# Output weight by units, late loads ahead of the sub-keys, one more warming product: a hybrid decoder layer on eight cores

## The chip, the cores and the metric

The kernel runs on the 8 cores of one Trainium2 chip, one program on all of them. The metric is device time in microseconds (us) of the slowest core, as the median of several runs. Each core has a TensorE (PE, products; PEld is its weight load), a VectorE (DVE), a ScalarE (ACT), a GpSimd (POOL) and a SyncE (SP), and 16 DMA engines. SP only issues DMAs here, one after the other, and waits for semaphores between them. TensorE's clock is granted by the chip at one of two levels, 1.2 and 2.4 GHz, and the profile gives the granted clock of each stretch as a share of full speed (1.00 or 0.50, or a mean of both).

## The reference

One decoder layer on 512 tokens of width 1024: two token mixers side by side, their gated sum through an output weight, a normalisation, a mixture of 16384 experts chosen by product keys, and a second normalisation.

```python
def mixer_sublayer(x, w_in, ..., w_br_fox, w_br_gla, w_o):
    proj = x @ w_in
    ...
    fox = fox_attention(...)
    gla = rms_norm(gla_attention(...), gla_norm_g) * jax.nn.silu(gog)
    merged = jax.nn.sigmoid(zf) * (fox @ w_br_fox) + jax.nn.sigmoid(zg) * (gla @ w_br_gla)
    return merged @ w_o

def peer_sublayer(x, wq, subkeys, u_tab, v_tab):
    q = (xt @ wq).reshape(T, 8, 2, 128)
    s = jnp.einsum('thpc,hpnc->thpn', q, subkeys)
    top_s, top_i = lax.top_k(s, 16)
    ...                                  # 16 of the 256 pairs of each head, softmax of their scores
    act = jax.nn.gelu(jnp.einsum('cd,chkd->chk', xc, u_tab[idx]))
    return jnp.einsum('chk,chkd->cd', act * gate, v_tab[idx])

x = layer_norm(ALPHA * x + mixer_sublayer(x, ...), ln1_g, ln1_b)
x = layer_norm(ALPHA * x + peer_sublayer(x, ...), ln2_g, ln2_b)
```

Each core computes 64 rows of the output (its own tokens) and, for them, the keys and values of all 512.

## The kernel before

**Pieces and units.** The weights come as 104 pieces of 128x1024 floats (512 KB: 512 rows, one half of the inner dimension, by 256 columns). `ORDER` lists the chunks of 256 columns in the order of their use, and `pieces()` makes two pieces of each, half 0 and half 1. TensorE walks `PIECE_ORDER` from front to back; SP loads the same order, each piece into a slot of SBUF that an earlier piece or a tile has left. A unit is what is complete at one time: for the output weight `w_o` (chunks `wo0` to `wo3`) one chunk each. Two weights are in `BY_HALVES`: of them all four first halves are used before the first of the second halves. For `wo` the order before is therefore wo0 to wo3 with half 0, then wo0 to wo3 with half 1, and its units are complete with the fifth, sixth, seventh and last of its eight pieces.

**What is done behind a piece.** The table `BEHIND` names, for a chunk, the steps that each engine does after it. DVE and ACT go through the same chunks as TensorE: behind a chunk first `evacuate()` for the units that end there, then the steps of the table. `wo_fold0` to `wo_fold3` add the two partial sums of an output unit to the residual: ACT copies the odd half out of PSUM (L621), DVE adds `ALPHA * x_own` and the even half (L1288), adds the odd half (L1292), and takes statistics of the 256 columns (L1294). At `wo_fold0` ACT also loads its table for the square root (L736).

**The first normalisation** (`x10`): DVE joins the statistics (L1314), ACT takes the root (L739), DVE scales the rows (L1300), TensorE turns them (L1031), ACT and DVE apply gain and bias in the turned form (L743, L1306). Ahead of the turning TensorE does three products that nobody reads (`WARMING`, L1026). Then come the query weight `wq` (L883), its turned queries (L892), the first group's scores against the sub-keys (L1060), and DVE's search for the best keys. With the first expert's number GpSimd issues the first gather (L548): 128 rows of 8 KB from the expert table, for two times 64 tokens. There are 64 of them, 14 tiles deep (the last four in two parts); DVE multiplies each gathered tile with the rows (L1443), TensorE adds the weighted second halves (L1117).

**The late loads.** `XN` (the core's own rows, 256 KB) and `ln_cols` (gain and bias of the first normalisation, 8 KB) take the place of tiles used up earlier, as do the sub-keys `sk` (1 MB). SP issues them behind a piece of `wq`:

```python
if n == 2 * AT["wq", 1] + 1:
    sp.wait_ge(S["piece_used"], KV_END)
    sp.wait_ge(S["pv_full"], PAIRS)
    sp.dma_start(sk[:, :, :], subkeys).then_inc(S["sk_loaded"], 16)
    for dst, src in ((XN[:, :], x_own), (ln_cols[:, :, :], ln1_cols)):
        sp.dma_start(dst, src).then_inc(S["late_loaded"], 16)
```

`KV_END` is the last piece of keys and values (used at the end of L848); `pv_full` at `PAIRS` is the last pair of the attention's values (L1003), which comes a little after. L425 is the second wait, L426 the sub-keys, L428 the two others. `wo_fold` on DVE waits for both of `late_loaded`.

**The beginning.** TensorE first does `START_WARMING` products of a tile of ones (L1067; in the profile a float32 product of 512 columns stands as two records), then the first pieces with rounded parts of `x` (L833), as the parts arrive.

Of the kernel before, what the change touches and what calls it, by code (L numbers as in the profile page):

```python
# [50 lines left out]
AT = {chunk: n for n, chunk in enumerate(ORDER)}  # L51


BY_HALVES = ("bf", "wo")


def fox_head(i, e):
# [4 lines left out]
def pieces():  # L62
    order = []
    for name, i in ORDER:
        if name not in BY_HALVES:
            order += [(name, i, 0), (name, i, 1)]
# [18 lines left out]
}  # L85
GLA_TURN_BEFORE = 4
# [103 lines left out]


ROUTE_BEFORE = {1: 2, 3: 3}
START_WARMING, WARMING = 3, 3
X1_BANK = (7, 5)


# [16 lines left out]
def decoder_layer(nc, xT, x_rows, x_own, key_bias, w_pieces, w_small, b_fgate, w_g2, b_g2, gla_g, ln1_cols, subkeys,  # L213
# [5 lines left out]
    with ExitStack() as ctx:  # L219
        ctx.enter_context(nc.allow_non_contiguous_dma(reason="small parameter loads"))  # L220

        def sem(name):
            return ctx.enter_context(nc.semaphore(name))
# [3 lines left out]
        def at(name, shape, dt, kb):  # L227
            size = 2 if dt == BF16 else 4
            for n in shape[1:]:
                size *= n  # L230
            start = origin + int(kb * KB)
            assert start + size <= 229344, (name, start + size)
            return nc.alloc_sbuf_tensor_at(name, shape, dt, offset=start)
# [77 lines left out]
        ln_cols = at("ln_gain_bias_cols", [P, 2, KD], F32, 206.21875)  # L311
# [3 lines left out]
        XN = at("x_own_rows", [OWN, D], F32, 36)  # L315
# [49 lines left out]
        S = {name: sem(name) for name in names}  # L365
# [49 lines left out]
        @block.sync  # L415
        def _(sp):
            def after(n):

                if n == 2 * AT["fv", 0] + 1:
                    sp.wait_ge(S["lo_made"], ROWS_END)  # L420
                    sp.dma_start(RRAW[:, :, :], x_rows.rearrange("(b p) d -> p b d", p=P)).then_inc(S["rows_loaded"], 16)
                if n == 2 * AT["wq", 1] + 1:

                    sp.wait_ge(S["piece_used"], KV_END)
                    sp.wait_ge(S["pv_full"], PAIRS)  # L425
                    sp.dma_start(sk[:, :, :], subkeys).then_inc(S["sk_loaded"], 16)  # L426
                    for dst, src in ((XN[:, :], x_own), (ln_cols[:, :, :], ln1_cols)):
                        sp.dma_start(dst, src).then_inc(S["late_loaded"], 16)  # L428
                if n == PIECES - 1:

                    sp.wait_ge(S["piece_used"], max(m for m in range(PIECES) if SLOT_KB[PLACE[m]] in (0, 4)) + 1)
                    for j, src in enumerate((ln2_g, ln2_b)):
                        sp.dma_start(ln2_rows[:, j, :], src).then_inc(S["ln2_loaded"], 16)

            def load_x(part):
                k = slice(2 * part, 2 * part + 2)
                sp.dma_start(XRAW[:, k, :], xT.rearrange("(k p) t -> p k t", p=P)[:, k, :]).then_inc(x_loaded[part], 16)

            def load_first(half):

                sp.dma_start(XRAW[:, half, :], xT[half * P:(half + 1) * P, :]
                             ).then_inc(x_loaded[0] if half else S["x_first"], 16)

            for half in range(2):
                load_first(half)
            for n in range(1, PIECES):

                if n == 1:
                    load_x(1)
                    load_x(2)  # L450
                elif n == 2:
                    load_x(3)

                    sp.dma_start(w_misc[:, :, :], w_small).then_inc(S["params_loaded"], 16)
                    sp.dma_start(bf_col[:, :], b_fgate).then_inc(S["params_loaded"], 16)
                    sp.dma_start(bg_col[:, :], b_g2).then_inc(S["params_loaded"], 16)
                    sp.dma_start(wg2[:, :], w_g2).then_inc(S["params_loaded"], 16)
                    sp.dma_start(kbias[:, :], key_bias.to_broadcast([FOX_HEADS, T])).then_inc(S["kbias_loaded"], 16)
                before = BEFORE[n]
                if before in PART_OF:  # L460

                    sp.wait_ge(S["lo_made"], PART_OF[before] + 1)
                elif before is not None:
                    sp.wait_ge(S["piece_used"], before + 1)
                elif SLOTS[PLACE[n]][2] == "decay":

                    sp.wait_ge(S["decay_made"], 2 * GLA_HEADS)
                elif SLOTS[PLACE[n]][2] == "q_turned":

                    sp.wait_ge(S["bq_made"], 1)  # L470
                elif SLOTS[PLACE[n]][2] == "squares_read":

                    sp.wait_ge(S["sq_made"], GLA_HEADS)
                elif SLOTS[PLACE[n]][2] == "gla_turned":

                    sp.wait_ge(S["gt_full"], 1)
                elif SLOTS[PLACE[n]][2] == "gv_used":
                    sp.wait_ge(S["piece_used"], GV_END)
                elif SLOTS[PLACE[n]][2] == "bg_used":
                    sp.wait_ge(S["piece_used"], BG_END)  # L480
                elif SLOTS[PLACE[n]][2] == "zf_used":
                    sp.wait_ge(S["piece_used"], ZF_END)
                elif SLOTS[PLACE[n]][2] == "zf_folded":
                    sp.wait_ge(S["fold_done"], len(FOLD))
                elif SLOTS[PLACE[n]][2] == "scored":
                    sp.wait_ge(S["s_full"], PAIRS)
                elif SLOTS[PLACE[n]][2] == "kv_near_end":
                    sp.wait_ge(S["piece_used"], KV_NEAR_END)
                elif SLOTS[PLACE[n]][2] == "kv_used":
                    sp.wait_ge(S["piece_used"], KV_END)  # L490
                sp.dma_start(raw[PLACE[n]][:, :], w_pieces[n, :, :]).then_inc(raw_loaded[PLACE[n]], 16)
                after(n)
            sp.wait_ge(S["y_made"], 1)
            sp.dma_start(out[:, 0:HALF], Y[0:OWN, :]).then_inc(S["y_stored"], 16)
            sp.wait_ge(S["y_stored"], 32)
# [1042 lines left out]
```

## Time and profile before

| | |
|---|---|
| runs | 450.6, 451.5, 452.55 us; median 451.5 |
| the profiled execution | 448.35 us, of which the span of the slowest core 446.6 us |
| spans of the cores | 440.0 to 446.6 us |
| PE, DVE, ACT, POOL busy | 75%, 48%, 26%, 18% of the span |
| bytes | 130.2 MB by DMA, 292 GB/s over the span |
| gathers | 67.1 MB of these, by GpSimd's queue |

The span runs from the first to the last instruction of a core. Up to about 220 us the stages are the projections and the two mixers, where TensorE is busy nearly all the time; from about 235 us on the gathers fill the DMA engines. A busy TensorE at half clock counts as busy too, so the granted clock has to be read beside it. Core 7 is the one that the page shows.

### The profile page before, as it was taken

The page shows a single profiled execution, that of the slowest core. Times are in us where ns is not written, and L with a number is a line of the kernel's source. Part 1 is how long each engine was busy: PE and PEld are TensorE (multiplying, and loading weights), DVE is VectorE, ACT ScalarE, POOL GpSimd, SP SyncE. Part 2 cuts the span into 40 slices and gives each one's busy share as a digit, 9 for nine tenths or more (in the row PEclk, how much of TensorE's full clock was granted, in tenths as well). Part 3 has the DMA queues.
Part 4 walks back from the last instruction along what each step waited for, and adds up shares of the span by engine and source line. Part 5 has one row for each costly group of instructions (what it writes and reads, how often), then busy time and mean ns, then how long its engine had stood idle before and what let it go on. Part 6 is the DMA issues. An engine that isn't in the chain of part 4 may idle for free.

```text
span 446.6 us, 5840 instructions; the slowest of 8 cores (440.0 to 446.6 us)
## 1 busy us (share of the span) xinstructions
PE 335.9 (75%) x2280; PEld 213.0 (48%) x2280; DVE 214.1 (48%) x490; ACT 115.6 (26%) x205; POOL 81.2 (18%) x99
## 2 busy tenths in 40 slices
PE   7999999999999999999887285264753444545443
PEld 3776788977887697697464241011211111111110
DVE  2625596231522432312535099999744444434462
ACT  3628741324723645302231032111000000000001
POOL 5000000000000000000007402172852343434100
PEclk9999999999999999999989566685965686686768
DMA  6999568882799999399978999999999999999992
GB/s 186 344 336 307 169 204 229 275 287 98 201 334 340 340 314 340 118 275 338 319 268 236 332 343 340 345 316 343 337 340 339 340 342 343 318 340 332 347 317 91
DMA packets 28991, 130.23 MB, mean 292 GB/s; under 512 B 3586, under 2 KB 3906, under 8 KB 21156
## 3 DMA queue, kind: packets, MB, share of 16 engines
q0 software_dynamic: 9792, 67.11, 44.6%
q1 hardware_dynamic: 17412, 59.89, 41.3%
q10 hardware_dynamic: 1760, 2.85, 2.8%
q8 instruction: 18, 0.29, 0.3%
q14 instruction: 9, 0.07, 0.1%
HBM read 129.55 MB, written 0.29 MB: 291 GB/s over the span
## 4 chain that ended last, share of the span: by engine, by line
PE 49%; DMA 28%; DVE 11%; issue 5%; another core or an unknown queue 3%; POOL 1%; ACT 1%; SPq 1%; POOLq 0%; DVEq 0%; ACTq 0%
DMA gathered<-in_uv_tab,expert 17%; PE bank L816 12%; PE bank L867 11%; PE bank L848 10%; DMA gathered<-in_uv_tab,row_of_u_and_v 6%; PE bank L1117 3%; PE bank L883 3%; PE bank L960 3%; DMA piece_raw<-in_w_pieces 3%; DMA ln_gain_bias_cols<-in_ln_cols 2%; DVE u_products L1443 2%; PE bank L833 1%; PE bank L985 1%; PE bank L892 1%
## 5 line engine op out<-in xcount | busy, mean ns | idle before, releaser
L1117 PE MATMUL bank<-gathered,select 128*64 128x512 f32 x256 | 84.4, 821 | 86.9 <-DVE select L1454 86.7
L548 POOL DMA_INDIRECT gathered<-in_uv_tab,expert x60 | 66.2, 1104 | 321.2 <-DVE expert L1384 225.4
L1443 DVE CUSTOM_DVE_ANT_0 u_products<-gathered,x_rows 128x1024 f32<-128x1024 f32 x64 | 77.0, 1225 | 59.6 <-DMA gathered<-in_uv_tab,expert 58.2
L1117 PEld LDWEIGHTS bank<-gathered,select 128*64 128x64 f32 x256 | 23.0, 188 | 149.0 <-DVE select L1454 100.9
L1130 DVE TENSOR_TENSOR piece_lo<-piece_raw,piece_hi 128x1024 fp32r<-128x1024 f32 x19 | 22.7, 1222 | 38.1 <-ACT piece_hi L569 38.1
L784 ACT ACTIVATE coefficients<-u_dots 128x4 f32<-128x4 f32 x16 | 3.3, 205 | 141.7 <-DVE u_dots L1443 141.7
L848 PE MATMUL bank<-piece_hi,xT_hi 128*128 128x256 f32 x128 | 36.6, 286 | 0.0
L848 PE MATMUL bank<-piece_lo,xT_hi 128*128 128x256 f32 x128 | 36.2, 283 | 0.0
L848 PE MATMUL bank<-piece_hi,xT_lo 128*128 128x256 f32 x128 | 36.2, 283 | 0.0
L867 PE MATMUL bank<-piece_raw,x_ownT 128*64 128x256 f32 x288 | 33.1, 381 | 0.0
L816 PE MATMUL bank<-xT_hi,piece_hi 128*128 128x512 f32 x80 | 31.8, 397 | 0.0
L816 PE MATMUL bank<-xT_lo,piece_hi 128*128 128x512 f32 x80 | 31.2, 390 | 0.0
L816 PE MATMUL bank<-xT_hi,piece_lo 128*128 128x512 f32 x80 | 31.2, 389 | 0.0
L848 PEld LDWEIGHTS bank<-piece_hi,xT_hi 128*128 128x128 f32 x128 | 24.5, 192 | 1.5 <-issue 1.2
L867 PEld LDWEIGHTS bank<-piece_raw,x_ownT 128*64 128x64 f32 x288 | 19.8, 137 | 10.6 <-issue 1.4
L569 ACT ACTIVATE piece_hi<-piece_raw 128x1024 fp32r<-128x1024 f32 x19 | 19.8, 1056 | 19.1 <-DMA piece_raw<-in_w_pieces 18.8
L848 PEld LDWEIGHTS bank<-piece_hi,xT_lo 128*128 128x128 f32 x128 | 24.5, 192 | 0.0
L848 PEld LDWEIGHTS bank<-piece_lo,xT_hi 128*128 128x128 f32 x128 | 24.5, 192 | 0.0
L883 PE MATMUL bank<-piece_raw,x1T 128*64 128x256 f32 x128 | 18.1, 441 | 0.2 <-ACT x1T L743 0.2
L816 PEld LDWEIGHTS bank<-xT_hi,piece_hi 128*128 128x128 f32 x80 | 15.0, 188 | 5.1 <-issue 1.1
L816 PEld LDWEIGHTS bank<-xT_hi,piece_lo 128*128 128x128 f32 x80 | 15.0, 188 | 3.2
L816 PEld LDWEIGHTS bank<-xT_lo,piece_hi 128*128 128x128 f32 x80 | 15.0, 188 | 3.0
(252 smaller groups left out, 456.3 us busy)
## 6 DMA issues: line engine op xcount, KB each, us to landing
piece_raw<-in_w_pieces SPq DMA_DIRECT2D x103, 512.0 KB, 12.9
x_rows_raw<-in_x_rows SPq DMA_DIRECT2D x1, 2048.0 KB, 19.5
c_rows<-c_scratch ACTq DMA_DIRECT2D x16, 128.0 KB, 9.1
xT_raw<-in_xT SPq DMA_DIRECT2D x3, 512.0 KB, 10.4
subkeysT<-in_subkeys SPq DMA_DIRECT2D x1, 1024.0 KB, 10.1
gathered<-in_uv_tab,expert POOLq DMA_INDIRECT x60, 26.8
xT_raw<-in_xT SPq DMA_DIRECT2D x2, 256.0 KB, 7.1
piece_raw<-in_w_pieces ACTq DMA_DIRECT2D x2, 256.0 KB, 7.3
```

The costliest lines, as they stand in the source:

```text
L548: pool.indirect_dma_start(out=tiles[n % TILES][:, :], out_offset=None, in_=uv_tab, in_offset=bass.IndirectOffsetOnAxis(ap=place, axis=0)). ...
L569: act.activation(hi[j % SPLIT][:, :], raw[PLACE[n]][:, :], ACT.Copy).then_inc(S["hi_made"], 1)
L816: mm = pe.matmul(bank[:, :], w[s][:, c], x[:, k, :], start=(k == 0 and part == 0), stop=(k == KD - 1 and part == 2))
L833: mm = pe.matmul(bank[:, :], w[s][:, kk * COLS + blk * P:kk * COLS + (blk + 1) * P], x[:, k, :], start=(k == 0 and part == 0), stop=(k == ...
L848: mm = pe.matmul(bank[:, t2 * COLS:(t2 + 1) * COLS], x[:, k, t], w[s][:, c], start=(k == 0 and part == 0), stop=(k == KD - 1 and part == 2))
L867: mm = pe.matmul(bank[e * OWN:(e + 1) * OWN, place:place + COLS], stand, raw[PLACE[n]][:, c], start=begins and kk < 2, stop=k >= KD - 2, s ...
L883: mm = pe.matmul(bank[e * OWN:(e + 1) * OWN, 0:COLS], X1T[:, k, :], raw[PLACE[n]][:, c], start=k < 2, stop=k >= KD - 2)
L892: mm = pe.matmul(bank[r, place:place + moving.shape[-1]], stand[:, r], moving, start=start, stop=stop, skip_group_check=skip_group_check)
L960: mm = pe.matmul(bank[:, j % 2 * COLS:(j % 2 + 1) * COLS], r[:, kb, j * P:(j + 1) * P], a[:, kb, :], start=(kb == 0 and part == 0), stop=( ...
L1117: mm = pe.matmul(PS[0][half * OWN:(half + 1) * OWN, :], sel[b % 2][:, k - first, :], tiles[n % TILES][:, D + half * HALF:D + (half + 1) * ...
L1130: dve.tensor_tensor(lo[j % SPLIT][:, :], raw[PLACE[n]][:, :], hi[j % SPLIT][:, :].bitcast(F32), ALU.subtract).then_inc(S["lo_made"], 1)
L1443: dve.tensor_tensor_reduce(out=u_junk[n % 2][:, :], in0=tiles[n % TILES][:, 0:D], in1=X1[:, :], scale=1.0, scalar=0.0, op0=ALU.mult, op1=A ...
```

## The change

Three edits. `wo` leaves `BY_HALVES`, so its pieces are used unit by unit (wo0 half 0, wo0 half 1, wo1 half 0, ...), and the four `wo_fold` steps stand behind their own chunk in `BEHIND`. SP issues `x_own` and `ln_cols` between the two waits, ahead of the sub-keys, which stay behind the second wait. `START_WARMING` goes from 3 to 4.

```diff
--- before.py
+++ after.py
@@ -51,7 +51,7 @@
 AT = {chunk: n for n, chunk in enumerate(ORDER)}
 
 
-BY_HALVES = ("bf", "wo")
+BY_HALVES = ("bf",)
 
 
 def fox_head(i, e):
@@ -80,7 +80,7 @@
     "zg1": "values2 values3", "zf1": "gla_turn0", "zg2": "scores4 scores5 exp4 exp5", "zg3": "gates1",
     "fv2": "probs4 probs5", "zf2": "values4 values5", "zf3": "gates2", "bg0": "scores6 scores7 exp6 exp7",
     "fv3": "probs6 probs7", "bf0": "values6 values7", "bf3": "merged_turn0 merged_turn1",
-    "wo2": "wo_fold0 wo_fold1", "wo3": "wo_fold2 wo_fold3 x10", "wq1": "peer_scores0 x1_rows0",
+    "wo0": "wo_fold0", "wo1": "wo_fold1", "wo2": "wo_fold2", "wo3": "wo_fold3 x10", "wq1": "peer_scores0 x1_rows0",
     "wq6": "peer_scores1 peer_scores2", "wq7": "peer_scores3",
 }
 GLA_TURN_BEFORE = 4
@@ -190,7 +190,7 @@
 
 
 ROUTE_BEFORE = {1: 2, 3: 3}
-START_WARMING, WARMING = 3, 3
+START_WARMING, WARMING = 4, 3
 X1_BANK = (7, 5)
 
 
@@ -422,10 +422,10 @@
                 if n == 2 * AT["wq", 1] + 1:
 
                     sp.wait_ge(S["piece_used"], KV_END)
+                    for dst, src in ((XN[:, :], x_own), (ln_cols[:, :, :], ln1_cols)):
+                        sp.dma_start(dst, src).then_inc(S["late_loaded"], 16)
                     sp.wait_ge(S["pv_full"], PAIRS)
                     sp.dma_start(sk[:, :, :], subkeys).then_inc(S["sk_loaded"], 16)
-                    for dst, src in ((XN[:, :], x_own), (ln_cols[:, :, :], ln1_cols)):
-                        sp.dma_start(dst, src).then_inc(S["late_loaded"], 16)
                 if n == PIECES - 1:
 
                     sp.wait_ge(S["piece_used"], max(m for m in range(PIECES) if SLOT_KB[PLACE[m]] in (0, 4)) + 1)
```

TensorE at the output weight, from the last turned rows to the warming ahead of the first normalisation. `mergedT` is the turned sum of both mixers, `bank` numbers are those of PSUM; a row is the four products of one piece.

```order
 L892 MATMUL bank5<-fold_155,fox_rows_gated_66 64x64 x8
 L867 MATMUL bank3<-piece_raw16_94,mergedT_176 64x256 x4
-L867 MATMUL bank0<-piece_raw30_108,mergedT_176 64x256 x4
-L867 MATMUL bank1<-piece_raw31_109,mergedT_176 64x256 x4
-L867 MATMUL bank2<-piece_raw32_110,mergedT_176 64x256 x4
-L867 MATMUL bank3<-piece_raw33_111,mergedT_176 64x256 x4
-L867 MATMUL bank0<-piece_raw35_113,mergedT_176 64x256 x4
-L867 MATMUL bank1<-piece_raw36_114,mergedT_176 64x256 x4
+L867 MATMUL bank3<-piece_raw30_108,mergedT_176 64x256 x4
+L867 MATMUL bank0<-piece_raw31_109,mergedT_176 64x256 x4
+L867 MATMUL bank0<-piece_raw32_110,mergedT_176 64x256 x4
+L867 MATMUL bank1<-piece_raw33_111,mergedT_176 64x256 x4
+L867 MATMUL bank1<-piece_raw35_113,mergedT_176 64x256 x4
+L867 MATMUL bank2<-piece_raw36_114,mergedT_176 64x256 x4
 L867 MATMUL bank2<-piece_raw18_96,mergedT_176 64x256 x4
 L1026 MATMUL bank6<-fox_rows_gated_66,fold_155 128x512 x3
```

Slots and banks are the same; each unit's two pieces now stand together, so that bank 3 (unit 0) is complete with the second piece instead of the fifth, bank 0 with the fourth, bank 1 with the sixth. The last row of the output weight stands where it stood.

ScalarE at the same place: the copies of the odd halves and the table load of the square root.

```order
 L732 ACTIVATE mergedT_176<-bank5 128x256
 L621 ACTIVATE w_o_odd_rows_70<-bank3 64x256
-L621 ACTIVATE w_o_odd_rows_70<-bank0 64x256
 L736 ACT_TABLE_LOAD
 L736 ACTIVATE spare_173<-one_col_162 128x1
+L621 ACTIVATE w_o_odd_rows_70<-bank0 64x256
 L621 ACTIVATE w_o_odd_rows_70<-bank1 64x256
 L621 ACTIVATE w_o_odd_rows_70<-bank2 64x256
```

The table load now stands behind the first copy instead of the second.

SyncE's queue around the late loads.

```order
 L491 DMA piece_raw27_105<-in_w_pieces 128x1024
-L426 DMA subkeysT_187<-in_subkeys 128x2048
-L428 DMA x_own_rows_177<-in_x_own 64x1024
-L428 DMA ln_gain_bias_cols_175<-in_ln1_cols 128x16
+L426 DMA x_own_rows_177<-in_x_own 64x1024
+L426 DMA ln_gain_bias_cols_175<-in_ln1_cols 128x16
+L428 DMA subkeysT_187<-in_subkeys 128x2048
 L491 DMA piece_raw28_106<-in_w_pieces 128x1024
```

The two small loads stand ahead of the sub-keys, and with them ahead of the wait for `pv_full`. DVE's and GpSimd's orders are unchanged; TensorE's has besides this the one more product of ones at the beginning.

## Rows read from the trace of the kernel before

**Rows 1.** The page's 40 slices of 11.2 us: DMA share in tenths.

```profile
DMA  6999568882799999399978999999999999999992
```

**Rows 2.** Stretches of core 7: us, busy by engine (x), PEclk, DMA share, GB/s.

```profile
10.00:13.00 3.00, 3.00 (x9) 2.32 (x8) 2.33 (x4) 1.70 (x4) 0.00 (x0) 0.51 0.89 294
225.00:228.00 3.00, 3.00 (x16) 1.66 (x14) 0.00 (x0) 0.38 (x1) 0.00 (x0) 0.51 1.01 320
234.00:235.00 1.00, 1.00 (x12) 0.67 (x10) 0.93 (x9) 0.21 (x1) 0.79 (x1) 1.00 0.00 0
```

**Rows 3.** Timeline of core 7 (start, us, engine, line, op): first gather, a stop.

```profile
234.21 1.09 POOL L548 DMA_INDIRECT gathered<-in_uv_tab,expert  x1 [225.36 <-DVE expert L1384]
...
252.42 0.38 ACT L626 ACTIVATE peer_q_rows<-bank 128x256 f32<-128x256 f32 x1 [12.17 <-remote]
```

**Rows 4.** Timeline of core 7, output weight to first normalisation.

```profile
211.44 7.08 PE L867 MATMUL bank<-piece_raw,mergedT 128*64 128x256 f32 x64
211.66 0.39 ACT L732 ACTIVATE mergedT<-bank 128x256 f32<-128x256 f32 x1 [0.55 <-PE bank L892]
...
216.36 0.41 DVE L1288 SCALAR_TENSOR_TENSOR h<-x_own_rows,bank 64x256 f32<-64x256 f32 x1 [5.87 <-DMA ln_gain_bias_cols<-in_ln_cols]
...
217.24 1.28 ACT L736 ACT_TABLE_LOAD   x1
...
218.45 2.84 PE L1026 MATMUL bank<-fox_rows_gated,fold 128*128 128x512 f32 x6
...
220.05 0.39 DVE L1288 SCALAR_TENSOR_TENSOR h<-x_own_rows,bank 64x256 f32<-64x256 f32 x1
...
222.78 0.91 PE L1031 MATMUL bank<-ident,x_rows 64*128 64x64 f32 x8 [1.49 <-DVE x_rows L1300]
```

**Rows 5.** The stretch from 225 to 228 us on core 1.

```profile
225.00:228.00 3.00, 2.53 (x35) 1.85 (x31) 0.00 (x0) 0.77 (x2) 0.00 (x0) 1.00 0.98 296
```

**Rows 6.** The same place on core 0: output weight and first fold.

```profile
209.88 7.08 PE L867 MATMUL bank<-piece_raw,mergedT 128*64 128x256 f32 x64
...
214.49 0.41 DVE L1288 SCALAR_TENSOR_TENSOR h<-x_own_rows,bank 64x256 f32<-64x256 f32 x1 [5.56 <-PE bank L867]
```

**Rows 7.** Core 3: turning of the normalised rows, first gather.

```profile
221.04 0.91 PE L1031 MATMUL bank<-ident,x_rows 64*128 64x64 f32 x8 [1.34 <-DVE x_rows L1300]
...
230.87 1.09 POOL L548 DMA_INDIRECT gathered<-in_uv_tab,expert  x1 [221.49 <-DVE expert L1384]
```

**Rows 8.** Waits of SyncE's queue: us in total, times, longest.

```profile
SPq L425 <- PE bank L1003: 10.0, 1, 10.0
```

**Rows 9.** Timeline of core 7 around the late loads.

```profile
200.72 1.03 PE L995 MATMUL bank<-ident,probs 128*128 128x128 f32 x8
...
204.67 0.33 SPq L426 DMA_DIRECT2D subkeysT<-in_subkeys  x1
```

**Rows 10.** DMA issues, 190 to 222 us, core 7: KB, median us to landing.

```profile
ln_gain_bias_cols<-in_ln_cols SPq DMA_DIRECT2D x1, 8.0 KB, 10.7
```

**Rows 11.** Timeline of core 7's beginning, [idle before <-releaser] in brackets.

```profile
1.39 5.17 PE L1067 MATMUL bank<-ones 128*128 128x512 f32 x6 [1.39 <-POOL one_col L504]
...
8.44 0.73 PE L833 MATMUL bank<-xT_hi,piece_hi 128*128 128x512 f32 x2 [1.89 <-ACT piece_hi L585]
```

**Rows 12.** Chain of waits, core 7, beginning: start, us, what.

```profile
2.73 11.71 DMA piece_raw<-in_w_pieces
```

**Rows 13.** Timeline of core 6, where the data come soonest.

```profile
6.87 0.93 PE L833 MATMUL bank<-xT_hi,piece_hi 128*128 128x512 f32 x2
...
13.77 0.74 PE L833 MATMUL bank<-xT_hi,piece_hi 128*128 128x512 f32 x2 [0.89 <-ACT piece_hi L569]
```

**Rows 14.** Spans of two of the eight cores and their mean granted clock.

```profile
core 1: 445.2 us, clock 0.840
...
core 7: 446.6 us, clock 0.855
```

**Rows 15.** GpSimd's timeline on core 7: the fifteenth gather.

```profile
274.91 0.94 POOL L548 DMA_INDIRECT gathered<-in_uv_tab,expert  x1 [20.11 <-PE bank L1117]
```

## The prediction

> **What bounds the kernel now.** I read the stretches first, then the waits, then the timelines of single places. From the 23rd slice on, after about 246 us, the DMA share stands at nine tenths or more until the last slice [rows 1]: the gathers fill the DMA engines, and the end comes when their bytes are through. What can be gained there is an earlier first gather. Just ahead of it the DMA engines stand empty, with no byte between 234 and 235 us on core 7 [rows 2], although its first gather was issued at 234.21 [rows 3]: the stream of weights is done and the gathers wait for their first index. So time saved on the chain from the output weight to the first index should be time saved at the end, as long as that hole lasts. Up to there TensorE sets the pace, and what it loses to a slow clock or to waiting stays lost.
>
> The place of the change is that chain. On core 7 the output weight begins at 211.44 and its last product goes over to the warming at 218.45; yet the turning of the normalised rows (L1031) begins only at 222.78, after TensorE has idled 1.49 us for DVE [rows 4]. DVE is late because all four folds come in one row: the first waits for `ln_cols` until 216.36, the last begins at 220.05. After the turning the reader is to see a granted clock of 0.51 on core 7 [rows 2], the lower level of 1.2 GHz, and 1.00, 2.4 GHz, on core 1 [rows 5]; the same stretch reads between 0.51 and 0.87 on five cores (0, 2, 5, 6, 7) and 1.00 on three (1, 3, 4).
>
> **The change, part by part.** All sums are made against the profiled execution, 448.35 us with a span of 446.6. The runs' median, 451.5, lies 3.15 above it; I take the difference that I work out off the median.
>
> *Units one by one.* Eight pieces take 218.45 - 211.44 = 7.01 us, 0.876 each [rows 4]. On core 0, where nothing else delayed it, the first fold began 214.49 - 209.88 = 4.61 us after the first product [rows 6]: five pieces (4.38) and 0.23 for the result to be seen. With each unit's pieces together, the folds can begin at 1.98, 3.73, 5.49 and 7.24 us. One fold takes (220.05 - 216.36) / 3 = 1.23 us, less than the 1.75 between units, so they no longer queue, and only the last stays behind TensorE. It begins 7.24 us after the first product instead of 8.61 on core 7: **1.37 us**. On the cores where `ln_cols` came in time the first fold started at 4.61 and the others queued behind it: the last at 8.30 by three folds of 1.23, or at 8.46 by the idle of 1.34 on such a core [rows 7], 0.15 less than core 7's. I take the idle, which is measured: **1.22 us**. From the last fold to the turning 222.78 - 220.05 = 2.73 us remain, so the turning begins at 9.97. TensorE's warming ends at 221.29, 9.85 after the first product, just out of the way.
>
> Two new waits stand on this path. The second piece now needs the second half of the turned sum at 0.88 us; ACT's copy of it runs from 211.66 for 0.39, to 0.61 [rows 4]: no cost, with 0.27 of cover; if the copy were late, every unit behind it would be late by as much. ACT's table load of 1.28 [rows 4] now stands between the first and the second copy, and the second copy can begin at 3.73; the load, begun at about 2.4, ends by then: nothing.
>
> *The late loads.* SP stood 10.0 us before `pv_full` [rows 8] and issued the sub-keys at 204.67. The key and value pieces were used up when L995 began, at 200.72 [rows 9]. The two loads are now issued there. If `ln_cols` again takes 10.7 us [rows 10], it lands at about 212.1; the first unit is complete at 213.4, and the last fold would be late only if the first began after 211.44 + 7.24 - 3 x 1.23 = 215.0. At the old place it landed at 216.36 and would now cost 1.4 us, so this edit is what makes the first one whole on core 7; its own part is in the 1.37. The sub-keys keep their wait and are issued when they were; before, they had landed by 216.36 at the latest, when the load queued behind them had, and their use is some 12 us later. The pieces behind them in SP's queue come a little sooner. Nothing.
>
> *The slow clock.* From the turning to the first gather core 3, at full clock, takes 230.87 - 221.04 = 9.83 us [rows 7], core 7 234.21 - 222.78 = 11.43 [rows 3]: **1.60 us** lie in the clock. The clock falls after TensorE has waited for DVE. With the turning at 9.97 and the warming's end at 9.85 this idle shrinks from 1.49 or 1.34 to 0.1 or 0.2. The bounds are 0 (it falls all the same) and 1.60; I take 1.60, since what preceded the fall is almost gone, and it did not fall on three cores with all of the idle. The Trainium skill, in "TensorE: Matmul & The Clock Gate", section "Why this matters for your kernels", speaks against this term: it warns only of idle gaps longer than any in these rows, so that closing this one would give nothing, and by it the sum would lack the 1.60. The trace so far is against the rule, with half clock behind idles of 1.49 and 1.89 us.
>
> *The fourth product.* Three take 5.17 us [rows 11], so one takes 1.72 at most. On core 7 it fits into the idle of 1.89 that follows, after which the granted clock between 10 and 13 us was 0.51 [rows 2]. But the chain of this stretch is the second piece, on its way until 14.44 [rows 12], and products done sooner only wait for it: I take 0 on core 7, between a gain of 1.5 (those 3 us at full clock) and a loss of 1.7. On core 6, where the first real product followed the warming without a gap, it delays the start, but there TensorE waits 0.89 for the second piece later on [rows 13]: at most 0.8 lost, on a core that is not the last.
>
> **Sum.** Core 7: 446.6 - 1.37 - 1.60 = 443.6. Core 1, which kept its clock, 445.2 [rows 14] - 1.22 = 444.0. The slowest core goes from 446.6 to 444.0: 2.6 us, 448.9 from the median, a gain of 0.58%. A measurement of this kernel can tell about 0.5%, 2.26 us, from no change.
>
> **Rivals.** *The clock falls all the same.* The turning is eight short products and TensorE then waits again for the first columns of the turned rows, so there is still little work at that place. Then core 7 keeps 1.37 alone: 445.2, with core 1 at 444.0; 1.4 us, 450.1. The Trainium skill's rule above ends at the same time.
>
> *The gathers do not follow.* The weights' own stream ends late enough, or the gathers' rate varies enough between the cores, that an earlier index brings no earlier end. From the first gather core 7 took 446.6 - 234.21 = 212.4 us and core 3, whose span is 440.0, 209.1, so the length is not rigid. For it speaks that the DMA engines are full on either side of the hole; against it the hole itself. It would give 0 to 0.5 us: 451.3. That the early loads do nothing because they queue behind weights falls under this, with 215.0 as the point from which it costs.
>
> *Slower: TensorE's stop grows.* On core 7 TensorE stops in the turned queries while the gathers run, and ACT waits 12.17 us for something that the profile does not name [rows 3]. It is hidden because fourteen gathers are queued; the fifteenth was issued at 274.91 [rows 15], 40.7 us after the first. Fourteen gathers are 14.7 MB of 67.1, at the span's mean 292 GB/s 50 us: up to 9.6 us of cover, and little at a higher rate. One more product moves all later instructions of TensorE by a place; if the stop comes twice, 12.17 less some 5 of cover less the gain of 2.6 are about 4.6 us lost: 456. It decides once the fifteenth gather comes more than about 50 us after the first.
>
> **How the numbers follow.** My forecast 0.52, the clock 0.25, the gathers 0.13, the stop 0.10. The likeliest time is 448.9; its own range is 447.3 to 450.0, the upper part of it within 0.5%, the lower for cores that also gain at the start. Faster by over 0.5% (449.24 or less) holds most of the forecast and a little of the clock's case, 0.48; slower 0.10, the stop; the same 0.42. The range leaves out the stop and the far end of the gain: 447.0 to 451.7.
>
> **What would show it.** In the profile after: the four first operations of the folds at about 2.0, 3.7, 5.5 and 7.2 us behind the output weight's first product; idle before L1031 under 0.4; granted clock 1.00 after the turning on all cores; about 9.8 us from L1031 to the first gather everywhere, and that gather near 231 on the slowest core; the two loads issued near 201. The forecast is wrong if the clock falls there again, if the hole before the gathers closes before the gain is used up, or if the spans do not follow the first gather.

## The result and the profile after

The changed kernel takes 448.84 us (median of 7 runs, 447.98 to 466.95) against 451.5 of the kernel before (7 runs): ratio 0.9945, interval 0.9922 to 0.9969, faster by 0.55%. A second comparison, set 2 of the experiments below, gave 446.11 against 448.37 us: 0.9947, interval 0.993 to 0.9964. The medians in us count every execution; the ratios and the mean spans below leave out those in which one die was disturbed.

The profiled execution took 448.76 us; its slowest core is core 2. First the page's slices, TensorE's granted clock and DMA's share, in tenths:

```profile
PEclk9999999999999999999999586576976676866768
DMA  7999568882899999399989999999999999999991
```

Against [rows 1], the hole, which stood in the twenty-first and twenty-second slices (7 and 8 tenths), is down to an 8 in the twenty-first, and the slices behind it are full as before. The place of the change is read in the timeline of core 2 (start, us, engine, line, operation, and in brackets the idle time before it and what ended it):

```profile
200.45 0.58 SPq L426 DMA_DIRECT2D x_own_rows<-in_x_own  x1
201.07 0.58 SPq L426 DMA_DIRECT2D ln_gain_bias_cols<-in_ln_cols  x1
...
204.15 0.33 SPq L428 DMA_DIRECT2D subkeysT<-in_subkeys  x1
...
210.98 7.08 PE L867 MATMUL bank<-piece_raw,mergedT 128*64 128x256 f32 x64
...
213.00 0.41 DVE L1288 SCALAR_TENSOR_TENSOR h<-x_own_rows,bank 64x256 f32<-64x256 f32 x1 [2.97 <-PE bank L867]
214.72 0.41 DVE L1288 SCALAR_TENSOR_TENSOR h<-x_own_rows,bank 64x256 f32<-64x256 f32 x1 [0.41 <-PE bank L867]
...
216.45 0.41 DVE L1288 SCALAR_TENSOR_TENSOR h<-x_own_rows,bank 64x256 f32<-64x256 f32 x1 [0.38 <-PE bank L867]
...
217.99 2.84 PE L1026 MATMUL bank<-fox_rows_gated,fold 128*128 128x512 f32 x6
...
218.18 0.41 DVE L1288 SCALAR_TENSOR_TENSOR h<-x_own_rows,bank 64x256 f32<-64x256 f32 x1 [0.41 <-PE bank L867]
...
220.93 0.91 PE L1031 MATMUL bank<-ident,x_rows 64*128 64x64 f32 x8
...
230.76 1.09 POOL L548 DMA_INDIRECT gathered<-in_uv_tab,expert  x1 [222.36 <-DVE expert L1384]
```

Against [rows 4, 6] the folds no longer come in one row: they start 2.02, 3.74, 5.47 and 7.20 us behind the first product, each when its unit is complete, with DVE idle in between. The turning comes 9.95 us behind that product (11.19 before on cores 0 to 6, 11.34 on core 7), its row has no idle time before it, and the first gather comes 9.83 us after it. It is so on all eight cores; only the first fold of core 4 is later (2.41), which costs nothing. The clock behind the turning, in stretches of core 2 and then of core 7 (busy time by engine, granted clock, DMA share, GB/s):

```profile
222.50:225.00 2.50, 2.50 (x26) 2.22 (x25) 0.49 (x2) 0.66 (x2) 0.00 (x0) 1.00 1.03 336
225.00:228.00 3.00, 2.04 (x31) 1.37 (x30) 0.00 (x0) 0.77 (x2) 0.00 (x0) 1.00 1.00 341
```

```profile
225.00:228.00 3.00, 2.05 (x29) 1.40 (x27) 0.07 (x1) 0.77 (x2) 0.00 (x0) 1.00 0.96 336
...
230.00:231.00 1.00, 1.00 (x14) 0.64 (x12) 0.93 (x8) 0.28 (x1) 0.73 (x1) 1.00 0.00 0
231.00:232.00 1.00, 1.00 (x12) 0.69 (x10) 0.95 (x8) 0.39 (x1) 0.37 (x1) 1.00 0.00 0
```

The reader is to see 1.00, the 2.4 GHz level, where core 7 had 0.51 [rows 2]; all eight cores read 1.00 here. The second fence shows the hole ahead of the gathers, still empty on core 7 at 230 to 232.

One thing does not fit at first sight: the slowest span is 447.0, not less than before's 446.6 [rows 14], and core 2 takes 447.0 - 230.76 = 216.2 us from the first gather to the end where core 7 took 212.4. The kernel before was profiled at 448.35 us, 3.15 below the median of the runs beside it, and the kernel after 0.08 below its own. In sets 2 and 3 below the kernel before had medians of 448.37 and 448.93. So the two profiled spans are not of like executions; the ratios are taken within one comparison, and the trace of before was taken again (experiment 4).

### The profile page after: what moved, and what is told of

It is laid out like the page before. It is cut to its first block, busy times and chain, and to the rows that moved or that the text cites. A ratio compares the mean times of both kernels' runs of the same rounds, so it can differ in the third digit from the quotient of the medians.

```text
span 447.0 us, 5843 instructions; the slowest of 8 cores (443.0 to 447.0 us)
## 1 busy us (share of the span) xinstructions
PE 333.9 (75%) x2282; PEld 211.9 (47%) x2282; DVE 214.5 (48%) x490; ACT 116.0 (26%) x205; POOL 78.4 (18%) x99
## 4 chain that ended last, share of the span: by engine, by line
PE 52%; DMA 27%; DVE 8%; issue 6%; another core or an unknown queue 3%; ACT 1%; POOL 1%; SPq 1%; POOLq 0%; DVEq 0%; ACTq 0%
DMA gathered<-in_uv_tab,expert 18%; PE bank L867 14%; PE bank L816 12%; PE bank L848 10%; DMA gathered<-in_uv_tab,row_of_u_and_v 6%; PE bank L1117 4%; DMA xT_raw<-in_xT 3%; PE bank L960 3%; PE bank L883 2%; DVE u_products L1443 2%; PE bank L892 1%; PE bank L833 1%; PE bank L985 1%; PE bank L1003 1%
## 5 line engine op out<-in xcount | busy, mean ns | idle before, releaser
L1117 PE MATMUL bank<-gathered,select 128*64 128x512 f32 x256 | 87.3, 847 | 89.1 <-DVE select L1454 89.1
L548 POOL DMA_INDIRECT gathered<-in_uv_tab,expert x60 | 65.0, 1083 | 320.9 <-DVE expert L1384 222.4
L883 PE MATMUL bank<-piece_raw,x1T 128*64 128x256 f32 x128 | 16.1, 402 | 0.2 <-ACT x1T L743 0.2
```

What stands on the lines that cost most here:

```text
L548: pool.indirect_dma_start(out=tiles[n % TILES][:, :], out_offset=None, in_=uv_tab, in_offset=bass.IndirectOffsetOnAxis(ap=place, axis=0)). ...
L883: mm = pe.matmul(bank[e * OWN:(e + 1) * OWN, 0:COLS], X1T[:, k, :], raw[PLACE[n]][:, c], start=k < 2, stop=k >= KD - 2)
L1117: mm = pe.matmul(PS[0][half * OWN:(half + 1) * OWN, :], sel[b % 2][:, k - first, :], tiles[n % TILES][:, D + half * HALF:D + (half + 1) * ...
```

## The experiments

Twelve kernels were run in three sets of four, each set beside runs of the kernel before on the same chip; the twelfth is the kernel before itself, run for its trace. Besides the ratio, which rests on the slowest core, the **mean span** is given: the spans of the eight cores averaged over the executions that count, less the same for the kernel before in that set (446.62, 444.25 and 444.46 us); the figure behind ± is one standard error of that difference, from the scatter of the executions.

| kernel | set | us | ratio, interval | mean span |
|---|---|---|---|---|
| units alone | 1 | 450.47 | 0.9979 [0.9964, 0.9993] | -1.43 ± 0.24 |
| loads alone | 1 | 451.99 | 1.0003 [0.9987, 1.0018] | +0.12 ± 0.24 |
| fourth product alone | 1 | 450.86 | 0.9989 [0.9971, 1.0007] | +0.11 ± 0.33 |
| before, idle filled | 1 | 451.41 | 0.9992 [0.9973, 1.0012] | -0.41 ± 0.20 |
| after, again | 2 | 446.11 | 0.9947 [0.993, 0.9964] | -1.99 ± 0.15 |
| after, three at the start | 2 | 447.12 | 0.996 [0.9941, 0.9979] | -1.76 ± 0.15 |
| after, idle brought back | 2 | 447.68 | 0.9984 [0.9963, 1.0006] | -0.81 ± 0.26 |
| after, turning 4 us later | 2 | 452.56 | 1.0052 [1.0027, 1.0077] | +2.36 ± 0.29 |
| after, halves again | 3 | 447.82 | 0.9981 [0.9961, 1.0002] | -0.64 ± 0.18 |
| before, idle filled, again | 3 | 447.75 | 0.9984 [0.9969, 0.9998] | -0.65 ± 0.15 |
| units alone, again | 3 | 446.66 | 0.9966 [0.9946, 0.9986] | -2.01 ± 0.12 |

The rivals were those of the prediction: the clock falls all the same, or an earlier first gather brings no earlier end.

**1. One part at a time.** The changed kernel with the loads at their old place and three products at the start:

```diff
-START_WARMING, WARMING = 4, 3
+START_WARMING, WARMING = 3, 3
...
-                    for dst, src in ((XN[:, :], x_own), (ln_cols[:, :, :], ln1_cols)):
-                        sp.dma_start(dst, src).then_inc(S["late_loaded"], 16)
                     sp.wait_ge(S["pv_full"], PAIRS)
                     sp.dma_start(sk[:, :, :], subkeys).then_inc(S["sk_loaded"], 16)
+                    for dst, src in ((XN[:, :], x_own), (ln_cols[:, :, :], ln1_cols)):
+                        sp.dma_start(dst, src).then_inc(S["late_loaded"], 16)
```

> The output weight unit by unit, with the late loads at their old place and three warming products. My theory (the loads are what makes the units worth something): ln_cols lands some 4.9 us after the output weight's first product, as at 216.36 on core 7 before, so the folds still queue behind it, 1.23 us each, and the last begins at about 8.4 to 8.6; the turning (L1031) stays at about 11.2 to 11.3 behind the first product, the clock falls after the idle as before on several cores, time within 0.1% of before. Rival (the order of the pieces does it alone): folds at 2.0, 3.7, 5.5, 7.2, turning at 9.95, time 0.3 to 0.6% less.

The kernel before with the two loads moved, and with four products at the start:

> Only the late loads sooner. My theory: the first fold still waits for the fifth piece, 4.6 us after the first product, the last begins at 8.3 to 8.5, the turning at 11.2; the wait of the first fold for ln_cols is gone on every core; time within 0.1% of before. Rival (the loads alone pay, by what they free in SP's queue): the first gather comes 0.5 us or more sooner against the output weight's first product, and the time falls by 0.2% or more.

> Only the fourth warming product at the beginning. My theory: the granted clock between 8.4 and 13 us is 1.00 on nearly all cores, and still the start of L913 follows the landing of the second piece, so that the output weight's first product is moved by 0 to 0.8 us on the cores that had fallen; time within 0.2% of before. Rival (a good part of the gain is here): the slowest cores gain 0.8 us or more at L913 and the time falls by 0.2% or more. Rival (it harms): the first real product is put off on cores whose data come early and L913 with it, time 0.1 to 0.3% more.

And the kernel before with one more warming product ahead of the turning, which fills the idle time and leaves the order as it was:

```diff
-START_WARMING, WARMING = 3, 3
+START_WARMING, WARMING = 3, 4
```

> The kernel before with a fourth warming product ahead of the turning (0.85 us), which fills 0.85 of the idle of 1.34 and moves nothing else. My theory: the turning stays at 11.2 behind the output weight's first product, the granted clock from 225 to 228 us is 1.00 on all or nearly all cores, L1031 to first gather 9.8 us on these, 11.4 before on five of eight; time 0.2 to 0.35% less. Rival (the idle is not what lowers the clock): about five of eight cores still show 0.5 to 0.9 there, time the same.

Measured: units alone gained, 0.9979, more than its theory (within 0.1%) and less than its rival (0.3 to 0.6%); the other three are within 0.15% of no change with intervals that hold 1, so the idle-filled kernel missed the 0.2 to 0.35% of its theory. With the units alone the turning came 9.94 to 10.73 us behind the first product on cores 4 to 7, where the theory had 11.2 to 11.3: late norm columns cost a part of the units' gain there, not all of it. The traces say why filling the idle time showed little in this set. TensorE on cores 0 to 3 was granted less than its clock during the weights, here on core 2 of the run with the loads alone, in two long stretches, in three short ones, and at the warming and the turning:

```profile
100.00:140.00 40.00, 40.00 (x355) 32.20 (x354) 14.39 (x25) 19.15 (x39) 0.00 (x0) 0.95 0.77 249
140.00:180.00 40.00, 40.00 (x301) 32.15 (x300) 11.12 (x18) 18.02 (x26) 0.00 (x0) 0.95 0.99 313
...
120.00:122.00 2.00, 2.00 (x17) 2.00 (x17) 1.49 (x4) 1.94 (x2) 0.00 (x0) 0.81 1.03 297
128.00:130.00 2.00, 2.00 (x20) 1.35 (x22) 0.43 (x1) 1.58 (x3) 0.00 (x0) 1.00 1.00 348
218.00:220.00 2.00, 2.00 (x18) 1.22 (x16) 1.06 (x3) 0.53 (x2) 0.00 (x0) 0.81 1.02 391
...
221.83 3.44 PE L1026 MATMUL bank<-fox_rows_gated,fold 128*128 128x512 f32 x6
225.65 0.92 PE L1031 MATMUL bank<-ident,x_rows 64*128 64x64 f32 x8 [0.38 <-DVE x_rows L1300]
```

The long stretches read 1.00 in the profiles before and after. The 0.95 is a mean of 1.00 and 0.81, and 0.81 is neither of the two levels named at the start: the granted clock had a third value in this set, and what set it stays open. In this set's profiles these four cores reached the output weight 191.8 to 193.7 us behind the first product of the attention (L913), instead of 189.81; ten of the sixteen profiles of cores 4 to 7 were slowed too, to 191.4 or 191.5. On cores 0 to 3 the slower TensorE also came later to the end of its warming, three products in 3.44 us in place of 2.84, so that its idle time ahead of the turning was only 0.36 to 0.74 us there with the loads alone and with the fourth product alone, and the first gather came 9.82 to 9.85 us behind the turning. These cores, among which the slowest was in 30 of 34 executions of the kernel before, thus had nothing to win from a filled idle: with it their mean span changed by +0.05 ± 0.33 us, that of cores 4 to 7 by -0.86 ± 0.26. So the clock's part in the time had to be measured where TensorE kept its clock up to the output weight, as it did in sets 2 and 3.

**2. The change again, without its fourth product, and with the idle time back.**

> The changed kernel itself once more, beside the four that follow and on the chip that runs them. Theory (the three parts work together: units one by one need the loads early, and the clock is kept): ratio 0.994 to 0.996 again, below the 0.998 of the units alone. Rival (the parts only add up: units alone 0.9979, loads alone 1.0003, fourth product alone 0.9989): ratio 0.997, and the first result was partly luck of the chip. In the trace: folds at 2.0, 3.7, 5.5 and 7.2 us after the first product of the output weight on cores whose clock was whole up to there, and 9.8 us from the turning to the first gather on all cores.

> The changed kernel with three warming products at the beginning in place of four. Theory (the fourth product costs and gives nothing): the granted clock in 8.4 to 13 us falls again on some cores, to 0.63, but the first product of the attention (L913) starts at 19.6 to 22 us as before, and the ratio is that of the changed kernel within 0.1%. Rival (the half clock at the beginning costs what it loses): L913 starts up to 1 us later on the cores where it falls, and the ratio is 0.2% above that of the changed kernel.

> The changed kernel with one warming product before the turning in place of three, so that TensorE stands idle for about 1.7 us ahead of it, longer than in the kernel before (1.34 to 1.49 us). Theory (idle time ahead of the turning brings the half clock behind it): on several cores the granted clock falls to about 0.5 behind the turning and the time from the turning to the first gather is 11.4 us in place of 9.8; ratio 0.2 to 0.35% above that of the changed kernel. Rival (an idle stretch this short does nothing to the clock; what slowed it in the kernel before was something else): 9.8 us on all cores and the changed kernel's ratio within 0.1%.

The two last are the changed kernel with one number each:

```diff
-START_WARMING, WARMING = 4, 3
+START_WARMING, WARMING = 3, 3
...
-START_WARMING, WARMING = 4, 3
+START_WARMING, WARMING = 4, 1
```

The change repeated its ratio, 0.9947. Without the fourth product the clock in 8.4 to 13 us fell on two cores (0.50 on core 2, 0.65 on core 5), and the mean span lost 0.23 ± 0.17. That lies at the edge of the scatter, and the ratios, 0.13% apart, have intervals that overlap. The traces show nothing in the mean: the first product of the attention began at 20.61 us in the mean of the 48 cores profiled with four products, and at 20.61 on the 64 with three, and from there to the output weight every core of sets 2 and 3 took 189.8 us. On core 2 here it began at 23.19, later than the 19.6 to 22 that were expected.

With the idle time back the folds and the turning stayed at 7.2 and 9.95 us. Core 1, then core 0, of that run:

```profile
217.01 1.13 PE L1026 MATMUL bank<-fox_rows_gated,fold 128*128 128x512 f32 x2
219.95 0.91 PE L1031 MATMUL bank<-ident,x_rows 64*128 64x64 f32 x8 [1.81 <-DVE x_rows L1300]
231.46 1.09 POOL L548 DMA_INDIRECT gathered<-in_uv_tab,expert  x1 [221.54 <-DVE expert L1384]
222.50:225.00 2.50, 2.50 (x15) 2.29 (x13) 0.00 (x0) 0.38 (x1) 0.00 (x0) 0.50 1.00 359
```

```profile
220.87 0.91 PE L1031 MATMUL bank<-ident,x_rows 64*128 64x64 f32 x8 [1.81 <-DVE x_rows L1300]
230.70 1.09 POOL L548 DMA_INDIRECT gathered<-in_uv_tab,expert  x1 [221.56 <-DVE expert L1384]
222.50:225.00 2.50, 2.50 (x28) 2.25 (x27) 0.42 (x2) 0.61 (x2) 0.00 (x0) 1.00 0.98 336
```

The same 1.81 us of idle time, the 1.2 GHz level behind it on core 1 and 11.51 us to the first gather, 2.4 GHz on core 0 and 9.83 us. Cores 1, 3, 4 and 7 fell, the other four did not. The time rose by 0.9984 / 0.9947 = 1.0037, just over the 0.2 to 0.35% that were expected, the mean span by 1.18 ± 0.27 us; four of eight cores at 1.5 to 1.7 us are 0.8, where the four are those of the one profiled execution. The rival by which an idle stretch this short does nothing falls. The Trainium skill, "TensorE: Matmul & The Clock Gate", section "Why this matters for your kernels", warns only of longer idle gaps between bursts of products; here the trace does not agree, with a half clock behind 1.81 us here, and behind 1.34 in the kernel before (experiment 4).

**3. Does the end follow the first gather?** The changed kernel with eight warming products ahead of the turning:

```diff
-START_WARMING, WARMING = 4, 3
+START_WARMING, WARMING = 4, 8
```

> The changed kernel with eight warming products before the turning in place of three: the turning and the first gather come about 4 us later, with the clock kept. Theory (the end follows the first gather): the time grows by 3.5 to 4.5 us, ratio about 1.003 to 1.005 against the kernel before. Rival (the gathers do not follow, because another thing sets their start or their pace): the time grows by under 1.5 us, ratio below 0.998, and the stretch from the first gather to the end is 2.5 us or more shorter than in the changed kernel.

Core 1 of that run:

```profile
218.09 7.13 PE L1026 MATMUL bank<-fox_rows_gated,fold 128*128 128x512 f32 x16
225.16 0.71 PE L1031 MATMUL bank<-ident,x_rows 64*128 64x64 f32 x8
235.00 1.09 POOL L548 DMA_INDIRECT gathered<-in_uv_tab,expert  x1 [226.60 <-DVE expert L1384]
```

The turning came at 14.07 us in place of 9.95, 4.12 later, on every core; the first gather still 9.83 behind it. The mean span rose by 4.36 ± 0.30 us, from 1.99 below that of the kernel before to 2.36 above it, the ratio by 1.0052 / 0.9947, that is 4.7 us of 446.11. The stretch from the first gather to the end was 213.2 us in the mean of the eight cores, against 212.3 in the changed kernel, and so did not shrink. The rival's 1.5 us falls. What the delay adds can be seen as empty DMA time: the shares not used in the half-microsecond stretches from 224 to 242 us add up to 8.0 us a core (mean of eight) here, 4.3 in the changed kernel of the same set, and 5.8 and 5.7 in the two profiles of the kernel before (the empty stretch of [rows 2] is part of the first).

**4. The units and the clock, each alone, and before again.** The changed kernel with the halves back and the idle time filled:

```diff
-BY_HALVES = ("bf",)
+BY_HALVES = ("bf", "wo")
...
-    "wo0": "wo_fold0", "wo1": "wo_fold1", "wo2": "wo_fold2", "wo3": "wo_fold3 x10", "wq1": "peer_scores0 x1_rows0",
+    "wo2": "wo_fold0 wo_fold1", "wo3": "wo_fold2 wo_fold3 x10", "wq1": "peer_scores0 x1_rows0",
...
-START_WARMING, WARMING = 4, 3
+START_WARMING, WARMING = 4, 4
```

> The changed kernel with the output weight by halves again, and a fourth warming product before the turning so that TensorE does not stand idle there: early loads and whole clock stay, the units alone are undone. Theory (units bring the turning 1.24 us forward and the end follows): folds at 4.6, 5.9, 7.1 and 8.5 us, turning 11.2 us after the first product of the output weight, 9.8 us from there to the first gather on all cores, and the mean span of the eight cores 1.0 to 1.5 us above that of the changed kernel, that is 0.5 to 1.0 us below that of the kernel before; ratio 0.997 to 0.999. Rival (the clock alone carried the gain): mean span and ratio as in the changed kernel, 0.9947 within 0.001.

The idle-filled kernel and the units alone were run again:

> The kernel before with one more warming product before the turning, a second time, for the case that TensorE is not slowed in its long stretch ahead of the output weight. Theory (the clock behind the turning is worth 1.6 us on each core on which it falls, so in the mean 1.6 us times the share of such cores): first gather 9.8 us behind the turning on all cores, mean span 0.6 to 1.2 us below that of the kernel before, ratio 0.997 to 0.999. Rival (the gathers wait for something else on these cores): mean span and ratio as in the kernel before, within 0.1%.

> Units alone, with the loads at their old place and three warming products at the beginning, a second time, for the same reason. Theory (units need the early loads on cores where the norm columns land late): last fold at 7.2 to 8.7 us after the first product of the output weight, by core; mean span 0.3 to 0.8 us above that of the changed kernel without the fourth product, ratio 0.9965 to 0.998. Rival (the place of the loads is worth nothing): last fold at 7.2 on all cores and the ratio of the changed kernel, 0.9947 within 0.001.

> The kernel before itself, for its trace on the chip of these runs. Theory: some of the eight cores show the granted clock at about 0.5 behind the turning and 11.4 us from there to the first gather, the others 9.8; their number times 1.6 us, over eight, is what keeping the clock is worth in the mean span.

The kernel before, core 2 (of cores 2, 4 and 6 that fell; 11.52, 11.16 and 11.51 us from the turning to the first gather, 9.82 to 9.84 on the other five):

```profile
222.44 0.91 PE L1031 MATMUL bank<-ident,x_rows 64*128 64x64 f32 x8 [1.34 <-DVE x_rows L1300]
233.96 1.09 POOL L548 DMA_INDIRECT gathered<-in_uv_tab,expert  x1 [225.52 <-DVE expert L1384]
...
225.00:228.00 3.00, 3.00 (x19) 2.75 (x17) 0.00 (x0) 0.38 (x1) 0.00 (x0) 0.50 1.03 360
```

Idle filled, core 2:

```profile
216.70 3.70 PE L1026 MATMUL bank<-fox_rows_gated,fold 128*128 128x512 f32 x8
220.89 0.91 PE L1031 MATMUL bank<-ident,x_rows 64*128 64x64 f32 x8 [0.49 <-DVE x_rows L1300]
230.71 1.09 POOL L548 DMA_INDIRECT gathered<-in_uv_tab,expert  x1 [220.79 <-DVE expert L1384]
```

With 0.49 us of idle time left no core fell. Three cores at 1.6 us over eight are 0.6; measured 0.65 ± 0.15. That they agree so well is in part luck, since the three are those of one execution: the five of eight in the first profile of the kernel before would give 1.0. The same result, -0.64 ± 0.18, came from the changed kernel with the halves back: its early loads and its fourth product added nothing to what the clock gave. What the units bring is then the difference to the whole change, 1.99 - 0.64 = 1.35 ± 0.23 (of two sets), for a turning that is 11.20 - 9.95 = 1.25 us earlier. Within set 3 the same can be had without either of the other two edits: the units alone (-2.01) against before with the idle filled (-0.65), no core of either fallen, are 1.36 ± 0.15 us apart, for a turning that is 1.0 us earlier in the mean of the cores.

The units alone missed their expectation on one side. In the trace the norm columns came late where theory had them. Core 4:

```profile
204.78 0.58 SPq L428 DMA_DIRECT2D ln_gain_bias_cols<-in_ln_cols  x1
...
210.57 7.08 PE L867 MATMUL bank<-piece_raw,mergedT 128*64 128x256 f32 x64
215.10 0.41 DVE L1288 SCALAR_TENSOR_TENSOR h<-x_own_rows,bank 64x256 f32<-64x256 f32 x1 [5.49 <-PE bank L867]
...
218.79 0.39 DVE L1288 SCALAR_TENSOR_TENSOR h<-x_own_rows,bank 64x256 f32<-64x256 f32 x1
...
221.52 0.91 PE L1031 MATMUL bank<-ident,x_rows 64*128 64x64 f32 x8 [1.10 <-DVE x_rows L1300]
```

Issued at 204.78 and 10.3 us on their way, the columns let the first fold begin at 215.10, though its unit had been complete for some 2.5 us; DVE then runs the four folds without a pause, and the turning comes 10.95 us behind the first product. The row names TensorE as the releaser, which had long been done: it was the load. Core 2 (10.63) and core 6 (10.29) were late too, five cores were not: 0.25 us in the mean of eight, where 0.3 to 0.8 against the changed kernel without the fourth product had been expected. The measured mean span was not above that kernel's but 0.25 ± 0.19 below it (-2.01 against -1.76, in different sets), while the slowest cores gained less than with the whole change: 1.74 us in the mean of executions against 2.47. So the early loads are shown in the trace, and their worth in time is too small for these runs.

## Why the prediction came out right

**Units.** Predicted 1.22 us with folds at 1.98, 3.73, 5.49 and 7.24 and the turning at 9.97; measured folds at 2.02, 3.74, 5.47, 7.20 and the turning at 9.95, and 1.35 ± 0.23 us in time. The two new waits cost nothing, as argued.

**Late loads.** Issued at 200.45 and 201.07 (predicted near 200.7). The norm columns took 11.5 us on core 2, not 10.7, and landed at 212.6, 0.4 us ahead of the first fold; on core 4 they took 12.3, and its first fold waited, at no cost. That the first unit needs them is shown by the units alone; by themselves the loads were worth nothing (+0.12 ± 0.24 us), as argued.

**Slow clock.** Predicted 1.60 us on a core that falls; measured 11.16 to 11.52 less 9.83, 1.33 to 1.69 us, and 0.65 ± 0.15 in the mean of a set with three such cores. The first rival is refuted by sixteen cores of two profiles of the change at 9.8 us. That the time between work, not the little work at the turning, brings the fall where it comes is shown from both sides: filling it in the kernel before removes the fall, bringing it back in the changed kernel restores it.

**Fourth product.** Predicted 0 on core 7, between a gain of 1.5 and a loss of 1.7; measured a gain of 0.23 ± 0.17 in the mean span, and no earlier start of the attention in the mean (experiment 2). It did keep the clock of the beginning: with four products none of 48 profiled cores fell there, with three 18 of 64.

**Sum.** Predicted 2.6 us of the slowest core, 0.58%; measured 0.55% and 0.53%, with 1.25 us of the turning and 0.65 us of the clock in the mean span, 1.90, against 1.99 in all. That the slowest core gains more than the mean (2.47) fits with cores of late norm columns and a fallen clock being slow ones, which was only argued. That 448.9 lies so close to 448.84 is therefore in part luck: the sum was made on one execution, with a slowest core that had both losses.

**The gathers** followed, by 4.36 us for 4.12, and the hole is not used up: in the profile after, the empty time from 224 to 242 us is 2.6 us on the core with the least of it. But the step "446.6 to 444.0" can't be read in the two first profiles; the stretch from the first gather to the end differs between executions by as much as the whole gain (212.1 us in the mean of before's profile, 214.4 after). In the profiles of sets 2 and 3 it is 212.3 for the changed kernel and 212.5 for the kernel before.

**TensorE's stop** did not grow into the time. In the profile after it came twice on core 2, and the fifteenth gather there followed in time:

```profile
244.89 0.38 ACT L626 ACTIVATE peer_q_rows<-bank 128x256 f32<-128x256 f32 x1 [8.22 <-remote]
251.55 0.38 ACT L626 ACTIVATE peer_q_rows<-bank 128x256 f32<-128x256 f32 x1 [6.28 <-remote]
```

```profile
271.21 0.94 POOL L548 DMA_INDIRECT gathered<-in_uv_tab,expert  x1 [22.53 <-PE bank L1117]
```

But it had come twice before the change too; on core 7 the wait of [rows 3] was followed by a second one:

```profile
254.95 0.38 ACT L626 ACTIVATE peer_q_rows<-bank 128x256 f32<-128x256 f32 x1 [2.14 <-remote]
```

So the two waits are 14.5 us against 14.3, and the rival's condition, "if the stop comes twice", took for new what was there. The cores that showed such waits were 4 to 7 before and 0 to 3 after. The fifteenth gather comes 271.21 - 230.76 = 40.45 us behind the first, as before [rows 15], short of the 50 at which it would decide.

## What to carry to other kernels

Ahead of a stretch that only TensorE can shorten, look at the idle time just before it as well as at its products: behind an idle 1.3 to 1.8 us the work took 1.1 to 1.7 us longer on some cores, and one more throwaway product there is a cheap test of it. Where consumers of a long product queue behind its end, order its pieces so that each consumer's part is complete early, and then see that the consumer's other inputs are there. A gain well below the spread between executions is read within one set of runs, from the mean over cores and from one part put back at a time, not from two profiled spans.

## What the hardware showed besides

Over the profiles of all these kernels, the way from the turning to the first gather tells whether the clock fell (over 11 us, or 10.94 once, against 9.81 to 9.85). With no idle time before the turning or up to 1.10 us of it, no core of 80 fell. With 1.34 us or more, 15 of 32 did: five and three of eight in the two profiles of the kernel before, none and three of four with the loads and with the fourth product alone (cores 4 to 7), four of eight with 1.81 us. So an idle stretch stood ahead of every fall and did not bring it on every core: core 7 of the second profile of the kernel before kept its clock behind 1.85 us. What decides between cores of the same program stays open.

The granted clock of the weights' stretch (100 to 180 us) differed between sets, for kernels that are alike up to there: 0.95 to 0.97 on cores 0 to 3 in set 1, with 0.81 in shorter windows, 0.93 from 140 to 180 us on most of cores 4 to 7, and 1.00 on all cores in the later sets. A small change must therefore be compared with runs of the kernel before in its own set.
